# Conditioning by quarters, six open groups and a new order in the heads, in a two-layer HGRN2 and pooling backbone

### Which function is being tuned?

```python
def rmsnorm(x, w):
    y = x * lax.rsqrt(jnp.mean(x * x, axis=-1, keepdims=True) + EPS)
    return y * w
def reference(...):                       # SEQ 2048, D 1024, CTX 256, 8 heads of 128, chunks of 64
    # layer 0: bidirectional HGRN2
    shift, scale, gate = split(silu(c) @ ada_w[0] + ada_b[0])        # the conditioning (also of c_ctx)
    hx = rmsnorm(x, norm_w[0]) * (1 + scale) + shift
    hc = rmsnorm(ctx, norm_w[0]) * (1 + c_scale) + c_shift
    s_f, s_b = final states of the recurrence over hc
    f_f, f_b, i, q, z = split(hx @ w_in)
    f = lb + (1 - lb) * sigmoid(f_pre);  k = 1 - f;  log_f = log(f);  q = silu(q) * 128 ** -0.5
    o = gla(q, k_f, i, log f_f, s_f) + reversed gla(q, k_b, i, log f_b, s_b)   # chunkwise, 8 heads
    x = x + gate * ((rmsnorm(o, gnorm_w) per head * silu(z)) @ w_out)
    # layer 1: pooling
    hx = rmsnorm(x, norm_w[1]) * (1 + scale) + shift
    u, z = split(hx @ w_in)
    pooled = centred_mean(u, windows 2/4/8/16 in rows of 64) - u
    x = x + gate * (((pooled @ w_grp) * scale * silu(z)) @ w_out)
    return rmsnorm(x, final_norm_w)
```

### Which lines change?

- The opening: the conditioning comes in four quarters of columns (256 of shift and 256 of scale), each in two loads; the first two token tiles get their row sums by matmuls with ones; rounding, modulation and splitting go by quarters of the rows; six groups (two of gates, four of values) stay open in six banks and take one quarter after another. The order of the first groups and of the loads follows. The subtractions of the first four panels are on VectorE.
- GpSimd's other subtractions are two instructions of 512 columns in place of one of 1024.
- The heads: on TensorE the transposes of the normed output come before the third projection; on ScalarE the gates are done one direction at a time, the output's scale comes first, and the two copies of the gated output are there; VectorE's order is changed to suit.
- The second layer: squares by halves of a row, the norm's and the last scaling's halves shared between ScalarE and VectorE, the gate clamped before its exponential, and the last projection's groups taken in smaller parts.

```diff
+GROUPS += [("F", 0, _o, 0, gate_panel(0, 0)) for _o in range(2)]
+GROUPS += [("V", 0, _o, _h, PANEL_V + _h) for _h in range(2) for _o in range(2)]
+GROUPS += [("F", 0, _o, 1, gate_panel(0, 1)) for _o in range(2)]
...
+                cond_row(q)
+                cut_round(OPEN_PANEL[0], q)
+                first_mod(q)
...
+            def load_ada(i):
+                need(sp, "ada_k", i - 2)
+                q, half = divmod(i, 2)
+                dst = ada_ring[:, i % 3, :].rearrange("p (k s c) -> p k s c", k=4, s=2)
+                for part in range(2):
+                    c = part * D + 2 * P * q
+                    sp.dma_start(dst[:, :, part, :], ada[4 * half:4 * half + 4, :, c:c + 2 * P].rearrange("k p c -> p k c")
+                                 ).then_inc(s[f"ada_in{i % 3}"], 16)
...
-                pool.tensor_tensor(w_lo[:, b, 2 * q:2 * q + 2, :], raw(i).rearrange("p (k n) -> p k n", n=HALF),
-                                   w_hi[:, b, 2 * q:2 * q + 2, :].bitcast(FP32), ALU.subtract).then_inc(s["lo_done"], 1)
+                pool.tensor_tensor(w_lo[:, b, 2 * q, :], raw(i)[:, 0:HALF],
+                                   w_hi[:, b, 2 * q, :].bitcast(FP32), ALU.subtract)
+                pool.tensor_tensor(w_lo[:, b, 2 * q + 1, :], raw(i)[:, HALF:2 * HALF],
+                                   w_hi[:, b, 2 * q + 1, :].bitcast(FP32), ALU.subtract).then_inc(s["lo_done"], 1)
...
+            def cond_sums(i):
+                q, part = divmod(i, 2)
+                pe.wait_ge(s[f"ada_in{i % 3}"], 32 * (i // 3 + 1))
+                for k in range(4):
+                    ins = pe.matmul(bank[AROW][32 * k:32 * (k + 1), :], sil32[:, 4 * part + k, :],
+                                    ada_ring[:, i % 3, k * HALF:(k + 1) * HALF], start=(part == 0), stop=(part == 1),
+                                    skip_group_check=True)
...
+            for q in range(NQ):
...
+                    open_high(0, q)
+                    open_high(1, q)
...
+                    open_low(0, q)
+                    open_low(1, q)
+                    for g in (2, 3):
+                        open_high(g, q)
+                        open_low(g, q)
+                if q < NQ - 1:
+                    cond_sums(2 * q + 2)
+                    cond_sums(2 * q + 3)
+                open_high(4, q)
+                if q < NQ - 1:
+                    turn_cond(q + 1)
+                open_low(4, q)
+                open_high(5, q)
+                open_low(5, q)
...
             for h in range(HEADS + 2):
+                if h >= 2:
+                    out_scale(h - 2)
                 if 1 <= h <= HEADS:
                     gate_z(h - 1)
+                if h < HEADS:
+                    gate_sig(h, 0)
...
+                    gate_log(h, 0)
+                    gate_sig(h, 1)
+                    gate_log(h, 1)
...
-                    dve.tensor_copy(og_bf[:, h - 2, :], og[:, h % 2, :])
-                    dve.tensor_copy(og_hi[:, h - 2, :], og[:, h % 2, :]).then_inc(s["o_part"], 1)
+                    act.activation(og_bf[:, h - 2, :], og[:, h % 2, :], ACT.Copy)
+                    act.activation(og_hi[:, h - 2, :], og[:, h % 2, :], ACT.Copy).then_inc(s["o_part"], 1)
...
+            def row_rms(i, p, done, junk, rs_sem):
+                for half in range(2):
+                    j = i + 2 * half
+                    act.wait_ge(s[done], 2 * p + half + 1)
+                    step(act.activation(junk[half], x1[:, p, half * HALF:(half + 1) * HALF], ACT.Square,
+                                        accum_out=ssq[:, j:j + 1]))
```

More of the change, by code:

```diff
@@ L91 @@
 UNIT_OF = {g: u for u, g in enumerate(UNITS)}
+UNIT_AT = {GROUPS[g][1:4]: u for u, g in enumerate(UNITS)}
 VGROUPS = [i for i in range(G_HEAD) if GROUPS[i][0] == "V"]
@@ L148 @@
 LATE_ACC = (1, 0, 1, 2)
-STREAM = ([("w", n, q) for n in range(10) for q in range(4)]
+STREAM = ([("w", n, q) for q in range(4) for n in OPEN_PANEL]
+          + [("w", n, q) for n in range(OPEN, 10) for q in range(4)]
           + [("late", sec, k) for sec in range(4) for k in range(LATE)]
@@ L404, in weight_pieces @@
             if t < 4:
-                return [(2 + t // 2, 2 * (t % 2) + i) for i in range(2)]
+                return [(OPEN, t)]
             slot, pos = divmod(t + 1, 8)
@@ L456, in _ @@
             sp.dma_start(col[:, :], cols).then_inc(s["col_in"], 16)
[L458 to L461, removed]
             sp.dma_start(ident[:, :], consts[:, 0, :]).then_inc(s["const_in"], 16)
[L464 to L467, removed]
+            load_ada(0)
@@ L468, in _ @@
+            load_ada(1)
             load_turned(0)
[L469 to L472, removed]
+            load_piece(PIECE_OF["w", OPEN_PANEL[0], 0])
             load_turned(1)
[L474 to L487, removed]
+            load_piece(PIECE_OF["w", OPEN_PANEL[1], 0])
@@ new lines, in _ @@
+            load_ada(2)
+            load_ada(3)
+            load_piece(PIECE_OF["w", OPEN_PANEL[2], 0])
+            for q in range(1, NQ):
+                load_piece(PIECE_OF["w", OPEN_PANEL[0], q])
+                load_piece(PIECE_OF["w", OPEN_PANEL[1], q])
+                if q < NQ - 1:
+                    load_ada(2 * q + 2)
+                    load_ada(2 * q + 3)
+                load_piece(PIECE_OF["w", OPEN_PANEL[2], q])
+                if q == 1:
+                    sp.dma_start(tri_in[:, :, :], consts[:, 1:5, :]).then_inc(s["const_in"], 16)
+                if q == 2:
+                    load_natural(2)
@@ L488, in _ @@
+            for q in range(4):
+                load_piece(PIECE_OF["w", OPEN, q])
+            load_turned(2)
+            load_natural(3)
+            load_turned(3)
+            for slot in range(1, CTXF):
+                cut = slot <= NVAR
                 late = [l for tick in range(8 * slot, 8 * slot + 8) for l in late_pieces(tick)]
@@ L641, in chunk_mod @@
                 act.wait_ge(s["xs_done"], n + 1)
-                for k in range(KT // 2 if n < 2 else KT):
+                for k in range(KT):
                     ins = act.activation(xt[:, n % 2, k, :], xt[:, n % 2, k, :], ACT.Identity,
@@ L682, in _, with cond_row @@
[L682 to L693, removed]
+            def cond_row(q):
+                act.wait_ge(s["ada_k"], 2 * q + 2)
+                need(act, "set_pe", q)
+                act.activation(mrow[:, :], bank[AROW][:, :], ACT.Copy).then_inc(s["mrow_a"], 1)
@@ new lines, in first_rstd, with bound_rows @@
+            def first_rstd(n):
+                act.wait_ge(s["bc_done"], n + 1)
+                step(act.activation(bank[n][:, 0:P], bank[n][:, 0:P], ACT.Ln, scale=1.0 / D, bias=eps[:, 0:1]))
+                act.activation(first_rs[:, n, :], bank[n][:, 0:P], ACT.Exp, scale=-0.5).then_inc(s["rs_done"], 1)
+            def bound_rows(i, sem):
+                act.wait_ge(s["lb_mm"], i + 1)
+                for j in range(2):
+                    ins = act.activation(lb_row[:, i, j * HALF:(j + 1) * HALF], lb_bank(2 * i + j)[:, :], ACT.Copy)
+                ins.then_inc(s[sem], 1)
@@ new lines, in _ @@
+            bound_rows(0, "lb_part")
+            cond_row(0)
+            first_square(0)
+            cut_round(OPEN_PANEL[0], 0)
+            first_rstd(0)
+            first_square(1)
+            bound_rows(1, "lb_done")
+            cut_round(OPEN_PANEL[1], 0)
+            first_rstd(1)
+            cut_round(OPEN_PANEL[2], 0)
+            for q in range(1, NQ):
+                cond_row(q)
+                cut_round(OPEN_PANEL[0], q)
+                first_mod(q)
+                if q == NQ - 1:
+                    chunk_stats(2)
+                cut_round(OPEN_PANEL[1], q)
+                cut_round(OPEN_PANEL[2], q)
@@ L771, in _ @@
                 if h < HEADS:
[L772 to L784, removed]
+                    gate_log(h, 0)
+                    gate_sig(h, 1)
+                    gate_log(h, 1)
+                if h <= HEADS:
+                    for q in range(2):
+                        cut_round(PANEL_OWN + 2 + h, q)
+                if h < HEADS:
                     need(act, "o_q2", h - 1)
@@ L832, in _ @@
             for p in range(2):
-                act.wait_ge(s["x2_done"], 2 * p + 2)
-                inv_rms((u_sb[:, p, :], x1[:, p, :]), 20 + p, "x2_sq", p + 1, "x2_rs", D)
+                row_rms(22 + p, p, "x2_done", [pooled[:, 4 * p + 2 * half:4 * p + 2 * half + 2, :]
+                                               .rearrange("p k t -> p (k t)") for half in range(2)], "x2_rs")
+                act.wait_ge(s["y_done"], p + 1)
+                act.activation(x1[:, p, 0:HALF], u_sb[:, p, 0:HALF], ACT.Identity,
+                               scale=rstd[:, 22 + p:23 + p]).then_inc(s["fin_act"], 1)
         @block.vector
@@ new lines, in _ @@
+            cond_cols(0)
+            cut_rest(OPEN_PANEL[0], 0)
+            dve.wait_ge(s["mod_ready"], 1)
+            first_tile(0)
+            cut_rest(OPEN_PANEL[1], 0)
+            first_tile(1)
```

(121 more changed lines are left out.)

411 lines of the change are left out of this document (228 added, 183 removed).

### What does the profiler show before the change?

One profiled execution on the slowest core, in us unless ns is written; L12 is line 12 of the kernel. 1 busy time (PEld: TensorE's weight loads), 2 busy tenths in 40 slices (PEclk: granted clock), 3 DMA queues, 4 the chain that ended last, 5 costly groups with the idle time before them and its releaser, 6 DMA issues.

```text
span 817.0 us, 10777 instructions; the slowest of 8 cores (801.9 to 817.0 us)
## 1 busy us (share of the span) xinstructions
PE 743.4 (91%) x4008; PEld 538.7 (66%) x4008; DVE 497.7 (61%) x749; ACT 404.2 (49%) x754; POOL 389.7 (48%) x213
## 2 busy tenths in 40 slices
PE   5868998989989999999999999988898988789966
PEld 0236675766756777766777777678787876457944
DVE  4496664765775758577587606417756676573753
ACT  1155657445545443444535463337865765444411
POOL 0067154465464304114043753656777777668630
PEclk9989999998999999999999999999999999989988
DMA  8978435144052453442632150264333344656301
GB/s 260 312 217 251 135 91 183 62 155 129 27 183 100 146 188 120 150 170 92 199 101 99 56 142 11 76 204 135 110 104 121 121 124 125 175 173 184 104 1 51
DMA packets 30468, 110.00 MB, mean 135 GB/s; under 512 B 3408, under 2 KB 4688, under 8 KB 29392
## 3 DMA queue, kind: packets, MB, share of 16 engines
q1 hardware_dynamic: 30416, 109.31, 43.1%
HBM read 108.25 MB, written 1.05 MB: 134 GB/s over the span
## 4 chain that ended last, share of the span: by engine, by line
PE 37%; DVE 14%; POOL 14%; DMA 13%; issue 12%; ACT 10%; SPq 0%; DVEq 0%; POOLq 0%; ACTq 0%
POOL w_lo L543 9%; PE bank L1317 7%; PE bank L1318 7%; PE bank L1327 7%; DMA raw<-w_pan 4%; DMA xnat<-x_nat 3%; POOL l_t L562 3%; DMA ada_ring<-ada 2%; POOL lf_lo L555 2%; ACT w_hi L660 2%; PE bank L1337 2%; PE bank L1338 2%; DMA acc<-w_pan 2%; PE bank L1360 2%; PE bank L1420 2%
## 5 line engine op out<-in xcount | busy, mean ns | idle before, releaser
L543 POOL TENSOR_TENSOR w_lo<-raw,w_hi 128x1024 bf16<-128x1024 f32 x90 | 220.9, 2475 | 106.6 <-ACT w_hi L660 106.6
L1317 PE MATMUL bank<-w_hi,h_hi 128*128 128x512 f32 x608 | 254.9, 419 | 11.3 <-DVE h_lo L913 10.3
L1318 PE MATMUL bank<-w_hi,h_lo 128*128 128x512 f32 x608 | 240.0, 395 | 0.0
L555 POOL TENSOR_TENSOR lf_lo<-e_t,lf_hi 128x512 bf16<-128x512 f32 x36 | 46.3, 1287 | 228.5 <-DVE lf_hi L1053 228.5
L1327 PE MATMUL bank<-w_lo,h_bf 128*128 128x512 bf16 x608 | 148.2, 388 | 1.5 <-DVE h_bf L915 1.5
L1317 PEld LDWEIGHTS bank<-w_hi,h_hi 128*128 128x128 f32 x608 | 115.8, 190 | 46.1 <-issue 8.6
L1318 PEld LDWEIGHTS bank<-w_hi,h_lo 128*128 128x128 f32 x608 | 115.8, 190 | 24.8 <-issue 0.7
L660 ACT ACTIVATE w_hi<-raw 128x1024 fp32r<-128x1024 f32 x92 | 92.7, 1048 | 45.6 <-DMA raw<-w_pan 45.5
L1327 PEld LDWEIGHTS bank<-w_lo,h_bf 128*128 128x128 bf16 x608 | 58.9, 100 | 66.2 <-issue 9.7
L1337 PE MATMUL bank<-h_hi,w_hi 128*128 128x256 f32 x320 | 85.1, 302 | 4.4 <-ACT v_own L721 2.5
L1338 PE MATMUL bank<-h_lo,w_hi 128*128 128x256 f32 x320 | 80.4, 288 | 0.0
(11 more groups left out here) (198 smaller groups left out, 1182.0 us busy)
## 6 DMA issues: line engine op xcount, KB each, us to landing
raw<-w_pan SPq DMA_DIRECT2D x92, 512.0 KB, 4.8
raw<-ada_late SPq DMA_DIRECT2D x36, 512.0 KB, 4.5
acc<-w_pan SPq DMA_DIRECT2D x20, 512.0 KB, 6.2
xnat<-x_nat SPq DMA_DIRECT2D x18, 512.0 KB, 6.2
xt<-x_turn SPq DMA_DIRECT2D x18, 512.0 KB, 4.8
ada_ring<-ada SPq DMA_DIRECT2D x8, 1024.0 KB, 7.2
x<-x_nat SPq DMA_DIRECT2D x2, 512.0 KB, 7.2
wg<-w_grp SPq DMA_DIRECT2D x1, 1024.0 KB, 8.1
```

The source lines that it names most:

```text
L543: pool.tensor_tensor(w_lo[:, b, 2 * q:2 * q + 2, :], raw(i).rearrange("p (k n) -> p k n", n=HALF), w_hi[:, b, 2 * q:2 * q + 2, :].bitcast( ...
L555: pool.tensor_tensor(lf_lo[:, u % 3, :], e_t[:, u % 2, :], lf_hi[:, u % 3, :].bitcast(FP32), ALU.subtract).then_inc(s["f_lo"], 1)
L1317: pe.matmul(dst, hi[:, k, c], w_hi[:, b, k, :], start=(k == 0), stop=False)
L1318: pe.matmul(dst, lo[:, k, c], w_hi[:, b, k, :], start=False, stop=False)
```

### How long did it take before?

| what | before |
|---|---|
| median of 3 runs | 816.4 us |
| profiled execution | 818.75 us, span of its slowest core 817.0 us |
| spans of the 8 cores | 801.9 to 817.0 us |
| mean granted TensorE clock | 0.970 to 0.981 |
| TensorE busy | 743.4 us (91%) |
| VectorE, ScalarE, GpSimd busy | 497.7, 404.2, 389.7 us |
| moved by DMA | 110.0 MB, mean 135 GB/s |

### What happened to the run time?

The edit saved 4.3% of the run time.

The changed kernel took 780.18 us (median of 4 runs, 778.95 to 789.45) against 816.4 us for the kernel before: a ratio of 0.9571, 95% interval 0.9477 to 0.9665. Executions in the chip's second, slower state (here one of the kernel before, 838.9 us, which would make its median 817.84) are left out of every median in this text. The profiled execution took 780.16 us; its slowest core, core 6, spans 778.4 us.

What follows compares the result with a forecast made beforehand. The prediction took the opening to be bound by transfers and what they hold up, not TensorE. From 816.4 us it took 20 for the opening, 6 for the heads and 5 for norms and last projection: 785.4, say 786 us, range 772 to 803.

Steps and rivals of the forecast that it cites:

- The opening was put at -20 us: Opening: working by quarters while the matrix comes in ends six groups at 66 us, 23 us sooner; 3 us given back: -20.
- it took six groups to end at 66 us: Opening: about 15 MB at 275 GB/s arrive by 55 us, then 9.1 us of last-quarter work and 2 us rounding and subtraction.
- I gave 3 us back afterwards: After the opening, 150 to 250 us: TensorE only 93% busy, tied to GpSimd and natural-token loads, so 3 us return.
- The heads were put at -6 us: Heads: TensorE waits 12.8 us, 2 us in each of six heads, VectorE ending last; new order saves half: -6.
- The second layer was put at -5 us: Norms and last projection: halves in place of whole rows give 1 us at each of two norms, 3 us there: -5.
- The way to slower: VectorE limits the opening, cancelling its gain; in-order queues lengthen each of eight heads 1.5 us: about 828 us; slower 0.09.

### Why the forecast of the time was right, and where its steps were not

The forecast was 786 us, range 772 to 803; the measured time was 780.18 us. The direction and the time came out, but the parts of the sum did not: the opening was put too high and everything behind it too low, and that these errors nearly cancel is luck.

**Main cause.** Four things made the kernel faster, of like size. In the mean of eight cores the last matmul ends 36.7 us earlier (765.2 for 801.9). Put into the kernel before one by one, the new opening gives 8.2 us, the new order in the heads 12.0 and the new second layer 6.6; all three together, without the halving of GpSimd's subtractions, give 28.1, and the halving on top of them the other 8.6. These are readings of one execution of each kernel. The spans of all executions give 9.0, 12.8, 8.8 and 7.4 us.

**The opening was put at -20 us and is worth 8 to 9 alone.** The step had two errors. First, it took six groups to end at 66 us: the last piece of the conditioning there at 55 us, at 275 GB/s, and 11 us of work behind it. They ended at 74.7 (90.0 before). The rate was near that, 270 to 279 GB/s from 20 to 60 us, but the quarters come one behind the other through loads, sums, splits and projections. On the slowest core the last conditioning sum ended at 61.5 us, 6.5 later than forecast, and the work behind it took 14.5 us, with waits of TensorE of up to 2.4 us in a quarter for VectorE's split. Part was the layout of the loads: with the matrix in rows of 8 KB instead of pieces of 1 KB, and half as many loads, the groups ended at 70.6, which in the kernel's time made no difference that could be measured. Second, I gave 3 us back afterwards; it was 5.2 with the halved subtractions (15.3 at the groups' end, 10.1 at the heads' start) and 7.3 with the opening alone. TensorE ran ahead of what feeds it. It stood 3.73 us for a piece of the next panel's weights that had landed at 72.3 us but was rounded only at 79.7: ScalarE does that, and in its in-order queue gates stood ahead that waited for VectorE, busy with a subtraction. TensorE came back with matmuls of 0.63 us for 0.39, at a granted clock of 0.63 in the mean of 76 to 90 us, between its levels of 1.2 and 2.4 GHz.

**The heads were put at -6 us, half of a 12.8 us wait, and gave 12 to 13.** TensorE's wait behind VectorE was the right target, and for that wait the half was not far off: with VectorE reading the transposed output before the next head's scans instead of behind them, and TensorE's transposes moved forward to suit, the wait was gone, shorter ones took its place, and the heads fell by 7.4 us, from 137.6 to 130.2. The term was too small because it had nothing else in it: with the whole new order they took 125.4. On the slowest cores TensorE's idle time in the stage fell from 15.1 to 6.4 us, and its busy time for as many matmuls from 121.6 to 117.6, since its granted clock was 0.99 and no longer 0.96. The wait was for a bank of PSUM, the memory that matmuls write: the next head's output products could not start until the last reader of the bank in VectorE's iteration was through. It did not mean that VectorE was short of time; the reading only stood last in its order.

**The second layer was put at -5 us.** Its own part gave 6.6 in the end of the last matmul (8.8 in the spans of all executions): 7.9 less in the last projection, where the estimate had 3. The stretch from the transposes of the residual to the second layer's gate projections, where the estimate had its norms, got 1.9 us longer instead of shorter. In the changed kernel that stretch is 5.3 us shorter, 29.9 for 35.2, and it is so because of GpSimd.

**The halved subtractions were left out of the sum.** They cost GpSimd time (2.745 us for a piece instead of 2.475), and I saw no more in them. But a VectorE instruction of the split that meets a GpSimd subtraction does not end before it. On a 512-column half an instruction of the split took VectorE 2.6 to 2.8 us beside whole subtractions, 1.5 to 1.7 beside halves, and 0.41 to 0.69 alone. With the subtractions whole again, that stretch to the gate projections went back from 29.9 to 35.6 us and the kernel took 788.7 us. The Trainium skill says why, in "SBUF — State Buffer", section "SBUF: two separate sides": the pair of ports that VectorE and GpSimd share is an exclusive lock and goes to one of them "for the whole instruction". The traces agree, 2.6 us behind a whole subtraction and 1.5 behind a half. The section also limits this to VectorE instructions with two inputs in SBUF or in a two-port mode; the traces agree there too, since VectorE's modulation out of PSUM took 1.36 us for four beside whole subtractions and beside halves alike.

**The way to slower did not come, but one part of it was there.** It had VectorE as the limit of the opening and in-order queues lengthening the heads. The heads became shorter, and from 20 to 60 us VectorE was 34 to 61% busy. From 60 to 80 us it was 80% busy, though, and TensorE's waits from 20 to 76 us are nearly all for its splits, 7.7 of 8.0 us: a part of what the opening missed.

**What stays open.** The parts of the heads' order other than the early read, 4.8 us, were not taken apart. The halving was tried only on top of the other three changes, so what it gives by itself is not known. That the 3.73 us behind the sixth group come from ScalarE's queue is read from the trace and was not tried. The changed kernel and the one with whole subtractions have overlapping intervals in time (0.9477 to 0.9665 and 0.9596 to 0.9656); their difference rests on the mean of eight cores, 8.6 us at the last matmul of one execution each and 7.4 us in the spans of all.

### What carries over to other kernels?

When an engine waits on another for a buffer, look whether the reader that frees it merely stands last in an in-order queue; moving that read forward, with the transposes that feed it, took 7.4 us out of eight heads and did away with a wait of 12.8. The difference went to shorter waits that the long one had hidden, so price the next wait too. Where VectorE and GpSimd work side by side on SBUF, the length of GpSimd's single instruction is added to VectorE's latency: cutting it in two made GpSimd 11% slower for each piece and the kernel 8.6 us shorter in the mean of its cores. A gain in the first stage is discounted by what feeds the next: 15.3 us at the sixth group were 10.1 us at the start of the heads, and most of the difference is one wait for an operand that had arrived but stood in ScalarE's queue.

### What did the runs show of the hardware?

- A 128x512 cast on VectorE takes 0.41 us with GpSimd idle and 2.62 us beside GpSimd subtractions of 128x1024; a 128x1024 cast took 0.69 and 2.88 us. The shape of VectorE's instruction hardly matters then: the length is that of the other engine's.
- Loads of the same bytes in 1 KB pieces and, with half as many loads, in 8 KB rows, mixed with the same panels, on the slowest core of each kernel: 270 and 312 GB/s between 40 and 60 us, with the DMA engines 93 and 99% busy; between 20 and 40 us 279 and 273 GB/s, 96 and 86% busy. Divided by the busy share that is about 290 for the pieces and 316 GB/s for the rows in both stretches.
- TensorE's granted clock was 0.96 in the heads with 2 us of waiting in each, and 0.99 with the new order. Taking waits out gave back more than the idle time: the stage lost 12.7 us on these cores, 8.8 of it idle time and 3.9 busy time for as many matmuls.
